# Chunks four to seven of a piece go through the off-diagonal 64x64 tiles of TensorE, and the two halves of a piece are evacuated together

### What does this kernel compute?

```python
def wkv7_scan(r, decay, k, v, a, b):          # (B, T, H, N) float32, T = 1024, 16 heads of 64
    def step(S, inp):
        r_t, w_t, k_t, v_t, a_t, b_t = inp
        sa = jnp.einsum('bhvk,bhk->bhv', S, a_t)
        S = S * w_t[:, :, None, :] + sa[..., None] * b_t[:, :, None, :] + v_t[..., None] * k_t[:, :, None, :]
        y = jnp.einsum('bhvk,bhk->bhv', S, r_t)
        return S, y
    _, ys = lax.scan(step, S0, xs)
...
def reference(...):
    for i in range(2):
        h = rmsnorm(x, norm_g[i, 0])
        if i == 0:
            h, v_first = rwkv7_time_mix(h, ...)     # holds wkv7_scan
        else:
            h = swa_sink_attention(h, ...)
        x = x + rmsnorm(h, norm_g[i, 1])
        h = swiglu_ffn(rmsnorm(x, norm_g[i, 2]), ffn_w_gate_up[i], ffn_w_down[i])
        x = x + rmsnorm(h, norm_g[i, 3])
    return x
```

### Which lines change?

- Matmuls of chunks 0 to 3 stay as they were: head 0 on the tile from partitions 0-63 to 0-63, head 1 on 64-127 to 64-127 (`same`). Those of chunks 4 to 7 in the inversion's products, the turns and part of the scan go from 0-63 to 64-127 and from 64-127 to 0-63 (`cross`), so that their results lie with the heads exchanged. `both` issues them in turns: chunk c by `same`, chunk c + 4 by `cross`.
- All eight chunks are one group: results lie in the upper half of one bank and the lower half of the next, and each evacuation takes 128x512 at once. The slots of the levels are `W_AT` and `U_AT`, two slots apart.
- ScalarE's copy of the turned X is now three instructions (two of 64 partitions that exchange the halves of chunks 4 to 7, one of 128 partitions for chunks 0 to 3), plus two for the first X (`shift_x0`).
- The scan keeps three slots a chunk; it has one bank for the right side and solution and one for the state, and the product of L and V for the next chunk (`from_values`) is issued after the state's product.

```diff
+            def same(o, a, b, start):
+                for hh in HH:
+                    ins = mm(o[hh, :], a[hh, :], b[hh, :], start)
+                return ins
+            def cross(o, a, b, start):
                 for i, hh in enumerate(HH):
-                    a_i, b_i = (t[i] if isinstance(t, tuple) else t for t in (a, b))
-                    ins = mm(o[hh, :], a_i[hh, :], b_i[hh, :], start)
+                    ins = mm(o[HH[1 - i], :], a[hh, :], b[hh, :], start)
                 return ins
...
+            def both(o, a, b):
+                for c in range(4):
+                    same(o(c), a(c), b(c), True)
+                    ins = cross(o(c + 4), a(c + 4), b(c + 4), True)
+                return ins
...
+            def w_up(m, j):
+                pe.wait_ge(xt_r, NUP * j + m)
+                if 2 <= m <= 4:
+                    pe.wait_ge(t_free, turns(j, m))
+                elif m == NUP:
+                    pe.wait_ge(t_free, turns(j + 1))
+                both(A_, lambda c: Mh[:, c, :], lambda c: X[:, c, :]).then_inc(wf, 1)
+            def x_up(m, j):
+                pe.wait_ge(wr, NUP * j + m)
+                pe.wait_ge(xr, copies(j, m - 1))
+                if m == 1:
+                    pe.wait_ge(l_ready, j + 1)
+                both(T_, lambda c: Wc[:, c, :], lambda c: XT[:, c if c < 4 else c + 4, :]).then_inc(uf, 1)
...
-                    heads(B_[:, 2 * C:3 * C], Ktk[a][g][:, c, :], Vtk[a][g][:, c, :], True)
-                    heads(B_[:, 0:C], Lc[a][g][:, c, :], Vtk[a][g][:, c, :], False)
                     pe.wait_ge(s_ready, n + 1)
-                    heads(B_[:, 0:C], a_of(j, c8), S[:], False).then_inc(rhs_full, 1)
+                    over(R_[:, 0:C], a_of(j, c8), S[:], False).then_inc(rhs_full, 1)
+                    over(D_[:, 0:C], Ktk[a][:, c8, :], Vtk[a][:, c8, :], True)
...
+            def copy_x(m, j):
+                if m < NUP:
+                    act.wait_ge(xt_r, NUP * j + m + 1)
+                    act.activation(XT[HH[1], 8:12, :], inner_t[HH[0], 4:8, :], ACT.Copy)
+                    act.activation(XT[HH[0], 8:12, :], inner_t[HH[1], 4:8, :], ACT.Copy)
+                    act.activation(XT[:, 0:4, :], inner_t[:, 0:4, :], ACT.Copy).then_inc(xr, 1)
...
+            def mask_w(m, j):
+                dve.wait_ge(wf, NUP * j + m)
+                dve.tensor_tensor(Wc[:], cmp8(inner_a), each(m_t[m]), ALU.mult).then_inc(wr, 1)
+            def turn_x(m, j):
+                if m < NUP:
+                    dve.wait_ge(uf, NUP * j + m)
+                    dve.transpose(flat(X[:]), inner_t).then_inc(xt_r, 1)
...
+        W_AT = {3: 1, 7: 2, 11: 3, 15: 4, 19: 5}
+        U_AT = {5: 1, 9: 2, 13: 3, 17: 4, 21: 5}
+        TURN_AT = {6: 1, 10: 2, 14: 3, 18: 4}
```

More of the change, by code:

```diff
@@ L206, in build_program @@
         keep(s_b, "unused1", [P, 10736])
-        Vtk = [[keep(s_b, f"Vtk{a}{g}", [P, 4, C]) for g in range(2)] for a in range(2)]
-        XT, X = ([keep(s_b, f"{n}{g}", [P, 4, C]) for g in range(2)] for n in ("XT", "X"))
+        Vtk = [keep(s_b, f"Vtk{a}", [P, 8, C]) for a in range(2)]
+        X = keep(s_b, "X", [P, 8, C])
         bon = keep(s_b, "bon", [P, 2, NA])
         Rc = keep(s_b, "Rc", [P, 2, NA])
[L213 to L218, removed]
+        XT = keep(s_b, "XT", [P, 12, C])
+        Mh = keep(s_b, "Mh", [P, 8, C])
+        Wc = keep(s_b, "Wc", [P, 8, C])
+        Xf, Lc, Btk, Ktk = ([keep(s_b, f"{n}{a}", [P, 8, C]) for a in range(2)] for n in ("Xf", "Lc", "Btk", "Ktk"))
+        RBK = keep(s_b, "RBK", [P, 8, C])
         S = keep(s_b, "S", [P, C])
@@ L296, in build_program @@
             "R_ready", "rk_ready", "bonus_full", "bonus_ready"))
[L297 to L302, removed]
+        g_full, g_read, l_full, l_ready, m_ready, x0_ready = (sem(n) for n in (
+            "G_full", "G_read", "L_full", "L_ready", "M_ready", "XT0_ready"))
+        t_full, t_free = sem("turned_full"), sem("turned_copied")
+        wf, wr, uf, xr, xt_r = (sem(n) for n in ("W_full", "W_ready", "X_update_full", "XT_copied", "X_turned"))
+        lv_f, yp_f = sem("LV_done"), sem("y_chunk_done")
         rhs_full, rhs_sbr, sa_full, sa_sbr, ds_full, s_ready, sp_ready, y_full = (sem(n) for n in (
@@ L394, in build_program, with turns, copies @@
         NR = 2 * NHP
[L395 to L403, removed]
+        BK_A, BK_T, BK_R, BK_D, BK_Y, BK_X = 0, 2, 4, 7, 5, 6
+        NF = 24
+        NUP = LEVELS - 1
+        W_AT = {3: 1, 7: 2, 11: 3, 15: 4, 19: 5}
+        U_AT = {5: 1, 9: 2, 13: 3, 17: 4, 21: 5}
+        TURN_AT = {6: 1, 10: 2, 14: 3, 18: 4}
+        L_AT, X0_AT, G_AT = 0, 1, 22
+        U_B, U_K, U_V, U_R = 1, 2, 3, 4
+        def turns(j, u=1):
+            return 3 * j + j // 2 + u - 1
+        def copies(j, m):
+            return (NUP + 1) * j + m + 1
         def wait_prep(eng, r):
@@ L418, in build_program @@
         PREP_EARLY = [e for f in sorted(PREP_AT) if f < 0 for e in PREP_AT[f]]
-        POST_ALL = [e for f in range(2 * NSTEP) for e in POST_AT.get(f, ())]
+        POST_ALL = [e for f in range(NF) for e in POST_AT.get(f, ())]
         pool_splits = [k == "down0" for k, t in SEQ]
@@ L512, in load @@
                 if r >= 2:
-                    for g in range(2):
-                        sp.wait_ge(t_full[g], turns(r - 2, g, U_V) + 1)
+                    sp.wait_ge(t_full, turns(r - 2, U_V) + 1)
                 sp.dma_start(vin[:, r % 2, :], kv_d[SP_V, hp][:, cols]).then_inc(v_in[r % 2], 16)
@@ L609, in _ @@
             for j in range(NR + 1):
[L610 to L619, removed]
+                for f in range(NF):
+                    if j >= 1:
+                        scan(f, j - 1)
+                    if j < NR and f == L_AT:
+                        start_x(j)
+                    for e in PREP_AT.get(f, ()) if j + 1 < NR else ():
+                        prep(e, j + 1)
+                    for e in PREP_AT.get(f - NF, ()) if j + 2 < NR else ():
+                        prep(e, j + 2)
             pool.wait_ge(z_ready, NHP)
@@ L755, in a_of @@
-            def a_of(j, c8):
[L757 to L816, removed]
@@ new lines, in _, with gram, lower @@
+            A_, T_ = inner(BK_A), inner(BK_T)
+            def gram(j):
+                pe.wait_ge(bb_r, j + 1)
+                pe.wait_ge(ac_r, j + 1)
+                both(A_, lambda c: Bc[:, j % 2, tok(c)], lambda c: Ac[:, j % 3, tok(c)]).then_inc(g_full, 1)
+            def lower(j):
+                if j >= 1:
+                    pe.wait_ge(xr, copies(j - 1, NUP))
+                pe.wait_ge(kb_r, j + 1)
+                both(T_, lambda c: Kc[:, j % 2, tok(c)], lambda c: Ac[:, j % 3, tok(c)]).then_inc(l_full, 1)
@@ new lines, in turn @@
+            def turn(u, j):
+                a = j % 2
+                if u < U_R:
+                    if u == U_V:
+                        pe.wait_ge(v_in[a], 16 * (j // 2 + 1))
+                    src = {U_B: Bc, U_K: Kc, U_V: vin}[u]
+                    both(A_, lambda c: src[:, a, tok(c)], lambda c: i_c).then_inc(t_full, 1)
+                elif a:
+                    pe.wait_ge(rc_r, j // 2 + 1)
+                    for k, L in enumerate((Bc, Kc)):
+                        for c in range(4):
+                            ins = cross(A_(4 + 4 * k + c), L[:, a, tok(4 + c)], Rc[:, j // 2 % 2, tok(c)], True)
+                    ins.then_inc(t_full, 1)
@@ new lines, in a_of, with from_values @@
+            def a_of(j, c8):
+                return Ac[:, j % 3, tok(c8)]
+            R_, D_, Y_ = banks(BK_R), banks(BK_D), banks(BK_Y)
+            def from_values(n):
+                j, c8 = n // 8, n % 8
+                if c8 == 0:
+                    pe.wait_ge(t_free, turns(j, U_V) + 1)
+                    pe.wait_ge(l_ready, j + 1)
+                ins = same(R_[:, 0:C], Lc[j % 2][:, c8, :], Vtk[j % 2][:, c8, :], True)
+                if c8 >= 4:
+                    ins.then_inc(lv_f, 1)
@@ L818, in scan @@
             def scan(f, j):
                 c8, ph = f // 3, f % 3
-                g, c = c8 // 4, c8 % 4
+                c = c8 % 4
                 a, hp, u3 = j % 2, j // 2, j % 2 == 1 and c8 >= 4
                 n = 8 * j + c8
-                B_, Y_ = banks(BK_SC[n % 2]), banks(BK_Y)
                 yc = slice(c * C, c * C + C)
+                over = cross if c8 >= 4 else same
                 if ph == 0:
-                    pe.wait_ge(t_free[g], turns(j, g, U_V) + 1)
-                    pe.wait_ge(l_ready, 2 * j + g + 1)
@@ L841, in scan @@
                             pe.wait_ge(z_r, hp)
-                        heads(Y_[:, yc], Rc[:, hp % 2, yc], S[:], c == 0)
-                    pe.wait_ge(xr[g], 5 * j + 5)
+                        elif c >= 1:
+                            pe.wait_ge(yp_f, 3 * hp + c)
+                        cross(Y_[:, yc], Rc[:, hp % 2, yc], S[:], c == 0)
+                elif ph == 1:
                     pe.wait_ge(rhs_sbr, n + 1)
```

(151 more changed lines are left out.)

94 lines of the change are left out of this document (14 added, 80 removed).

### What did one profiled run look like?

The page is one execution under the profiler, slowest core; times in us unless marked ns, Lnnn a source line. Parts: engine busy times, 40 slices in busy tenths (PEclk is TensorE's granted clock), DMA queues, the critical chain, the costliest instruction groups (busy, mean ns, idle before and its releaser), DMA issues.

```text
span 1174.5 us, 35730 instructions; the slowest of 8 cores (1163.5 to 1174.5 us)
## 1 busy us (share of the span) xinstructions
PE 1111.3 (95%) x15624; PEld 989.3 (84%) x15624; DVE 603.5 (51%) x1159; ACT 461.2 (39%) x1130; POOL 295.7 (25%) x317
## 2 busy tenths in 40 slices
PE   4999999999899999999998999899999989799997
PEld 2847777887888898988887878799999979599997
DVE  4781114133777777777775542866656574530002
ACT  3143335222455555555654431544444442520001
POOL 0000111122544445445453321322223310200000
PEclk9999999999999999999999978999999989899999
DMA  7413343412121111211115022365565534458870
GB/s 254 144 57 141 143 161 126 152 54 92 43 71 40 39 40 39 73 42 40 40 40 181 4 79 67 120 188 185 173 194 181 179 92 158 151 173 303 289 256 18
DMA packets 45049, 141.54 MB, mean 121 GB/s; under 512 B 4768, under 2 KB 6944, under 8 KB 44896
## 3 DMA queue, kind: packets, MB, share of 16 engines
q1 hardware_dynamic: 39360, 119.29, 31.8%
q0 software_dynamic: 5392, 19.86, 4.3%
q10 hardware_dynamic: 144, 0.11, 0.0%
HBM read 121.94 MB, written 17.30 MB: 119 GB/s over the span
## 4 chain that ended last, share of the span: by engine, by line
PE 84%; DVE 9%; issue 3%; ACT 1%; DMA 1%; POOL 0%; DVEq 0%; ACTq 0%
PE ps L659 84%; DVE Wc L1666 1%; DMA h<-xT 1%; DVE y L1816 1%; DVE Lc L1658 1%; DVE Mh L1654 1%; DVE S L1690 1%; DVE xn L1837 1%; DVE Ac L1714 0%; DVE Mh L1656 0%; DVE T L1703 0%; PE ps L1128 0%; DVE st L1922 0%; DVE sc L1919 0%; DVE h L1571 0%
## 5 line engine op out<-in xcount | busy, mean ns | idle before, releaser
L659 PE MATMUL ps<-xhl,cwh 128*128 128x256 f32 x768 | 141.4, 285 | 2.3 <-POOL xhl L636 1.4
L659 PEld LDWEIGHTS ps<-xhl,cwh 128*128 128x128 f32 x768 | 119.9, 192 | 4.3 <-POOL xhl L636 2.2
L1375 ACT ACTIVATE cwh<-ring 128x1024 fp32r<-128x1024 f32 x74 | 78.7, 1063 | 104.6 <-PE ps L659 104.4
L659 PE MATMUL ps<-XT,Wc 64*64 64x64 f32 x2560 | 106.2, 221 | 10.5 <-DVE Wc L1666 4.2
L659 PEld LDWEIGHTS ps<-XT,Wc 64*64 64x64 f32 x2560 | 89.0, 135 | 31.0 <-issue 20.3
L659 PE MATMUL ps<-xhl,cwl 128*128 128x256 f32 x384 | 108.6, 283 | 0.0
L659 PE MATMUL ps<-X,Mh 64*64 64x64 f32 x2560 | 104.3, 220 | 0.6 <-DVE X L1662 0.5
L599 POOL TENSOR_SCALAR SP<-S,pend 128x64 f32<-128x64 f32 x120 | 65.1, 542 | 129.5 <-DVE S L1690 106.4
L659 PEld LDWEIGHTS ps<-X,Mh 64*64 64x64 f32 x2560 | 90.6, 136 | 2.2 <-issue 1.0
L1670 DVE STREAM_TRANSPOSE X<-ps 128x256 f32<-128x256 f32 x128 | 57.3, 448 | 57.5 <-PE ps L659 56.6
L1763 DVE TENSOR_TENSOR cwl<-ring,cwh 128x1024 fp32r<-128x1024 f32 x52 | 64.1, 1235 | 41.8 <-ACT cwh L1375 41.7
(11 more groups left out here) (237 smaller groups left out, 2551.0 us busy)
## 6 DMA issues: line engine op xcount, KB each, us to landing
ring<-wt SPq DMA_DIRECT2D x120, 512.0 KB, 4.6
craw<-wt SPq DMA_DIRECT2D x40, 512.0 KB, 5.4
wst<-wt SPq DMA_DIRECT2D x26, 512.0 KB, 3.9
kv_scratch<-ost POOLq DMA_DIRECT2D x16, 512.0 KB, 2.9
wa_scratch<-ost POOLq DMA_DIRECT2D x16, 512.0 KB, 2.9
T<-wa_scratch SPq DMA_DIRECT2D x32, 256.0 KB, 4.0
kin<-kv_scratch SPq DMA_DIRECT2D x16, 256.0 KB, 3.4
vin<-kv_scratch SPq DMA_DIRECT2D x16, 256.0 KB, 3.8
```

Of the source, the lines that this page charges most:

```text
L659: return pe.matmul(o, a, b, start=start, stop=stop, skip_group_check=True)
L1375: act.activation(c_hi_tile(n), ring[:, n % RING, :], ACT.Copy).then_inc(cw_hi, 1)
```

### What were the times without the change?

| | us |
|---|---|
| time, median of 2 runs | 1176.22 (1174.03 to 1178.41) |
| profiled execution, its own time | 1176.48 |
| its span, slowest core | 1174.5 |
| PE busy in the span | 1111.3 (95%) |
| DVE busy | 603.5 (51%) |
| ACT busy | 461.2 (39%) |
| POOL busy | 295.7 (25%) |

### Faster or slower?

Change in run time: +6.3%.

The changed kernel takes 1251.55 us (1250.82 to 1252.28, 2 runs) against 1176.22 us: 1.063 times the time before, 95% interval 1.059 to 1.068. It is slower by 75 us, and outside the range given.

What follows compares the result with a forecast made beforehand. TensorE, then the back and forth between engines, was taken to bound the recurrence. Five levels 15.5 us plus about 4 for the start; the piece was put at 23.1, 2 us less in 16 pieces, so 1145 us, range 1105 to 1205.

Steps and rivals of the forecast that it cites:

- the length of a level of the inversion: Inversion: product 0.66, mask 0.69, product 0.66, transpose about 0.85, 2.9 us, with semaphores 3.1; five levels 15.5 us.
- The recurrence is bound by TensorE at full clock, 25.2 us a piece: Kernel before: TensorE busy 96 of 100 us at full clock, behind it the back and forth between engines.
- The off-diagonal tiles run beside the diagonal ones and save 7 us a piece: A piece's 15 products, 14.0 us: two chunks pass in the time of one, so TensorE loses 7 us.
- Nothing hides the evacuations any longer; a level takes 3.1 us, five levels 15.5, the start of a piece 4: Inversion: with evacuations unhidden, products, mask, transpose and semaphores add up level by level, limiting the gain from TensorE's 7 us.
- A piece takes 23.1 us: Recurrence of the changed kernel: 2 us less a piece in 16 pieces, 32 us off, about 1145 us.
- the 2 us a chunk named for the scan: ScalarE: the scan's copies by themselves need 2 us a chunk, 16 a piece, with the turned X's copy in front.
- The start of a piece takes about 4 us: Start of each piece's inversion: about 4 us, added to 15.5 us for five levels.
- ScalarE's three copies are a price: ScalarE's copy grows from 2 x 0.385 to 1.15 us in one block, standing in front of the scan's copies.
- The way to the other side: Tiles don't run beside each other; ten steps a piece wait about 0.25 us more, 1216 us; slower by over 2%: 0.26.

Runs made afterwards that it cites:

- GpSimd's move: Changed kernel with GpSimd making the first X of the next piece in slot 23, not in slot 0 behind other work; 1.0523 times before (1238 us).
- the joined waits: Kernel before, with VectorE's mask of W and transpose of X of the first group also waiting for the second group's product; 1.0503 (1235 us).
- the two rearrangements: Changed kernel with turns of B, K, V in slots 5, 9, 13 and GpSimd's first X of the next piece in slot 23; 1.0411 (1225 us).

### Why was the prediction wrong?

The main cause of the measured outcome, 75 us slower, as far as its parts were isolated, is the merging of the two groups of chunks: it took away the work that filled TensorE's waits. Before, while VectorE masked or transposed one group, TensorE computed the other; it was idle for 2.5 us of the 50.7 us of two pieces. With one group it is idle for 16.7 us of 58.6. Two runs bear this out. The kernel before, with only VectorE's mask and transpose of the first group made to wait for the second group's product too, took 1.050 times its time (59 us more, idle 7.1 us of 57.8), at full clock. And the changed kernel with all its products put back on the diagonal tiles took 1.111 times (131 us more) with TensorE idle for 13.5 us of 66.8, so the structure loses and the tiles don't.

The step of the prediction that failed is the length of a level of the inversion, 3.1 us, five of them 15.5. From the mask of one level to the mask of the next the changed kernel took 4.7 us (mean of 112 pieces on all cores, 4.6 to 5.1 by level): the next product waits behind ScalarE's copies for the scan and of the turned B, K and V, and part of the time TensorE ran at half clock. How the 1.6 us more divide between the two wasn't isolated.

Point by point:

- *The recurrence is bound by TensorE at full clock, 25.2 us a piece.* Right for the kernel before. The full clock was then carried over to the changed kernel's products, and that was a second, smaller miss. With TensorE waiting, the granted clock fell to a mean of 0.85, moving between 1.2 and 2.4 GHz, and 32 matmuls took 0.85 us in place of 0.48 to 0.52. Over 56 intervals of two pieces, the 11 with a clock of 0.75 to 0.78 took 60.8 us (busy 45.6), the 27 with 0.88 to 0.94 took 57.4 (busy 40.1); a line through all leads to 54.8 us at full clock. That would make the clock 3.8 us of the 7.9 us lost in two pieces, and the kernel still slower than before. It is an estimate beyond the measured clocks, and slow chains and low clocks may have a common reason. Dummy matmuls that raised the clock to 0.95 and 0.97 made the kernel 1.072 and 1.076 times before, since they stood in the way themselves; busy time rose by 2.8 and 5.2 us less than the dummies' own work, which fits a clock effect of that size but doesn't prove it. By the Trainium skill, "TensorE: Matmul & The Clock Gate", section What's actually happening, TensorE's gate knows a half and a full rate and sets them by how busy it has been; the levels in this trace, 0.50 and 1.00 of full clock by the microsecond, agree.
- *The off-diagonal tiles run beside the diagonal ones and save 7 us a piece.* The mechanism was right: 32 small matmuls start in about the time that 16 took. Against the same structure without them, 57 us come off, 5.7 us of busy time a piece (53.3 to 41.9 us in two), at a mean clock of 0.85 against 0.94.
- *Nothing hides the evacuations any longer; a level takes 3.1 us, five levels 15.5, the start of a piece 4.* The mechanism was right and the size wrong; this is the failed step. The instructions had about the sizes forecast (product 0.69 us at full clock where 0.66 was forecast, mask 0.69, transpose 0.72 where 0.85 was). What was missing are the waits between them. Beside the mask and the transpose themselves, a level took 1.25 us from the end of the mask to the transpose and 2.1 from the end of the transpose to the next mask, where the sum had a product of 0.66 each time and 0.2 for all semaphores. In the piece read (from 589 us of the changed kernel's trace), the product behind the mask came 0.05 and 0.25 us after it, but the one behind the transpose 1.6 and 0.7 us: X was there at 592.84 us, and W started at 594.44, behind the copy of the turn, which on ScalarE stood behind the scan's copy. The sum took the inversion's chain as if the scan's steps ran beside it; on engines that keep the order of the program they run through each other.
- *A piece takes 23.1 us.* The terms named add up to 15.5 + 4 = 19.5 us, and nothing in the prediction gives the other 3.6 (the 2 us a chunk named for the scan is no term of it, and no row shows it: the scan's copies took 0.22 us each). Measured were 29.3 us: 18.9 from the first level's mask to the fifth's (forecast 4 x 3.1 = 12.4) and 10.4 for the fifth level and the start of the next piece (forecast 7.1). The 6.2 us above 23.1 are 99 us in 16 pieces, nearly all of the 107 us between forecast and measurement.
- *The start of a piece takes about 4 us.* It took some 7 us in the piece read, from the first product (582.2) to the first W (589.41), 3 of them in GpSimd's order of work; taking X earlier brought 13 us in all.
- *ScalarE's three copies are a price.* They weren't: one copy in their place, without the exchange of halves, changed nothing that can be measured (1.062 against 1.063).
- *What was missed:* W waits for ScalarE's copy of the turn since both use the same banks. Turns issued one slot earlier brought 19 us; with GpSimd's move 26 us, to 1.041 times before.
- *The way to the other side* was priced at 1216 us and rested on tiles that don't run side by side. They do; what it said of merged evacuations no longer hidden was the part that came true, and it doesn't need the other. Its price for them, 16 x 2.5 = 40 us, is below the 59 us that the joined waits took in the old kernel.

The joined waits (59 us) and the two rearrangements (26 us) together are more than the 75 us lost, and the tiles gave back 57 in the new structure. The structure costs 131 us at the old tiles. If the two parts add, which no run shows, as one was measured in the old kernel and the other in the new, 46 us of it are left that were not taken apart: the clock, the start of piece 0, the longer single evacuations and the new order of the slots may be in it. The joined waits alone also leave TensorE idle for 7.1 us of two pieces and not for 13.5, so the merged dependence is the largest part measured and not the whole.

### What carries over to other kernels?

- An engine at 96% busy may be busy because two independent halves cover each other's waits. Before merging them for wider instructions or more parallel tiles, write down what the engine will issue during each evacuation; if nothing is left, the waits can cost more than the shorter matmuls give (here 131 us against 57).
- Where two dependent chains share engines that keep the order of the program, each can wait for the other's steps. Take the time of a level from a trace in which they are interleaved, not from the sum of its instructions (here 4.7 us against 3.1), and check that the total forecast is the sum of its named terms.
- A kernel that lets TensorE wait may lose its clock too: read the granted clock beside the busy time, and price what is left on TensorE at both levels.

### What did the runs show of the hardware that was not expected?

- Four 64x64 tiles of fp32 matmuls nearly double the rate of two: 32 matmuls in 0.48 to 0.52 us, against 0.98 for 32 on the diagonal tiles and 0.466 for 16.
- The granted clock fell to half within a piece whose waits of TensorE were all under 1.4 us (559 to 600 us of the trace). Its mean was 0.85 in the changed kernel (idle 16.7 of 58.6 us), 0.94 with the products back on the diagonal tiles (13.5 of 66.8), and full in the kernel with the joined waits (7.1 of 57.8).
- Twice the width took about 1.6 times as long, and half the partitions saved nothing: VectorE's transpose from PSUM took 716 ns for 128x512 against 448 for 128x256, its mask 692 against 420, and ScalarE's copy of 64x256 took 376 to 381 ns against 384 for 128x256.
